# A routed-expert model on one core: slot table formed on TensorE, norm blocks that also transpose, streams that transpose their own input

**Profiler page.** The page is one execution under the profiler, slowest core; times in us unless marked ns, Lnnn a source line. Parts: engine busy times, 40 slices in busy tenths (PEclk is TensorE's granted clock), DMA queues, the critical chain, the costliest instruction groups (busy, mean ns, idle before and its releaser), DMA issues. The chain is left out here.

```text
span 4514.7 us, 52057 instructions
## 1 busy us (share of the span) xinstructions
PE 3520.9 (78%) x17658; PEld 2873.8 (64%) x17658; DVE 2716.2 (60%) x3483; ACT 2124.2 (47%) x2675; POOL 692.6 (15%) x308
## 2 busy tenths in 40 slices
PE   6767999836957999756987676699896887567987
PEld 5755776635746777534877455588775786356865
DVE  4657999755548999785455534444344564544545
ACT  3527999723427999664344102333233543024433
POOL 0015343400014344300001220000000010400000
PEclk9878999968978999878999778899998998788998
DMA  2018999821019999874110001111121210012222
GB/s 95 15 53 338 419 417 411 330 74 40 18 51 376 418 416 415 325 303 179 58 59 5 1 1 47 56 57 65 56 61 42 63 57 1 1 43 76 102 79 79
DMA packets 138621, 643.54 MB, mean 143 GB/s; under 512 B 22002, under 2 KB 34132, under 8 KB 74836
## 3 DMA queue, kind: packets, MB, share of 16 engines
q1 hardware_dynamic: 126340, 620.51, 35.8%
q0 software_dynamic: 10592, 16.81, 1.0%
q10 hardware_dynamic: 1536, 4.26, 0.2%
HBM read 636.87 MB, written 24.55 MB: 147 GB/s over the span
## 5 line engine op out<-in xcount | busy, mean ns | idle before, releaser
L1484 DVE TENSOR_TENSOR w_low<-w_raw,w_high 128x2048 fp32r<-128x2048 f32 x392 | 881.7, 2284 | 62.2 <-ACT w_high L1548 60.1
L1548 ACT CAST w_high<-w_raw 128x2048 fp32r<-128x2048 f32 x392 | 746.0, 1910 | 79.2 <-DMA w_raw<-in_moe_down_dram 40.6
L531 PE MATMUL banks<-w_high,x_high 128*128 128x512 f32 (+3 forms) x1324 | 522.0, 394 | 147.4 <-DVE w_low L452 118.8
L419 ACT CAST w_high<-w_raw 128x512 fp32r<-128x512 f32 (+3 forms) x321 | 190.5, 593 | 695.6 <-PE banks L531 623.1
L531 PE MATMUL banks<-w_low,x_high 128*128 128x512 f32 (+3 forms) x1324 | 505.8, 382 | 0.0
L531 PE MATMUL banks<-w_high,x_low 128*128 128x512 f32 (+3 forms) x1324 | 504.8, 381 | 0.0
L1388 PE MATMUL banks<-w_high,x_split 128*128 128x512 f32 x1024 | 418.1, 408 | 60.6 <-DVE w_low L1484 55.1
L1388 PE MATMUL banks<-w_low,x_split 128*128 128x512 f32 x1024 | 403.2, 394 | 0.0
L531 PEld LDWEIGHTS banks<-w_high,x_high 128*128 128x128 f32 x1324 | 256.8, 194 | 229.2 <-DVE w_low L452 152.9
L2472 PE MATMUL banks<-x_high,w_high 128*128 128x512 f32 (+1 forms) x1056 | 318.8, 356 | 37.8 <-DVE w_low L2512 37.8
L2472 PE MATMUL banks<-x_low,w_high 128*128 128x512 f32 (+1 forms) x1056 | 317.9, 355 | 0.0
(11 more groups left out here) (376 smaller groups left out, 6823.4 us busy)
## 6 DMA issues: line engine op xcount, KB each, us to landing
w_raw<-in_moe_gate_dram SPq DMA_DIRECT2D x132, 1024.0 KB, 10.6
w_raw<-in_moe_up_dram SPq DMA_DIRECT2D x132, 1024.0 KB, 10.2
w_raw<-in_moe_down_dram SPq DMA_DIRECT2D x132, 1024.0 KB, 10.9
w_raw<-in_w_ada_dram SPq DMA_DIRECT2D x48, 1024.0 KB, 10.6
w_raw<-in_ffn_w_up_dram SPq DMA_DIRECT2D x44, 1024.0 KB
w_raw<-in_ffn_w_down_dram SPq DMA_DIRECT2D x88, 256.0 KB, 2.7
w_raw<-in_w_cols_dram SPq DMA_DIRECT2D x48, 256.0 KB, 2.7
y<-expert_rows SPq DMA_DIRECT2D x8, 1024.0 KB, 8.9
```

The costliest lines, as they stand in the source:

```text
L419: act.copy(WS[0][:, rest % S, 0:w], W[:, rest, 0:w])
L531: ins_ = pe.matmul(psum_of(g), st[:, rest % S, a:b], mv[:, rest % S, x:y], start=start and first + second == 0, stop=stop and first == 1)
L1484: dve.tensor_tensor(WS[1][:, v % LOW, :], WR[:, v % RAW, :], WS[0][:, v % HIGH, :].bitcast(F32), ALU.subtract).then_inc(low, 1)
L1548: act.copy(WS[0][:, v % HIGH, :], WR[:, v % RAW, :]).then_inc(high, 1)
```

**Old kernel.**

| | before |
|---|---|
| median of 3 runs (lowest to highest) | 4522.56 us (4516.40 to 4523.04) |
| time of the profiled execution | 4516.56 us |
| its span in the profile | 4514.7 us |
| mean granted TensorE clock | 0.887 |
| PE busy | 3520.9 us (78%) |
| PEld busy | 2873.8 us (64%) |
| DVE busy | 2716.2 us (60%) |
| ACT busy | 2124.2 us (47%) |
| POOL busy | 692.6 us (15%) |

**Computes.**

```python
def first_block(h, ...):
    alpha = (2 * DEPTH) ** 0.25
    for i in range(2):
        y = swa_sink_gqa(h, ...) if i == 0 else mla(h, ...)      # project in, attend, project out
        h = layer_norm(alpha * h + y, ln_g[i, 0], ln_b[i, 0])
        y = hier_moe(h, ...)
        h = layer_norm(alpha * h + y, ln_g[i, 1], ln_b[i, 1])

def hier_moe(x, w_group, w_expert, w_gate, w_up, w_down):
    g_w, g_idx = lax.top_k(softmax(xt @ w_group), 1)             # 1 of 4 groups
    e_w, e_idx = lax.top_k(softmax(logits of that group), 2)     # 2 of its 8 experts
    weight = g_w * e_w / jnp.sum(e_w, -1, keepdims=True)
    order = jnp.argsort(expert)                                  # 1024 assignments by expert
    hid = silu(ragged_dot(xs, w_gate, sizes)) * ragged_dot(xs, w_up, sizes)
    return segment_sum(ragged_dot(hid, w_down, sizes) * weight, token)

def second_block(x, c, xc, ...):
    for layer in range(2):
        u = modulate(rmsnorm(x, norm_mix_g), sh1, sc1) @ w_in    # the same for xc
        x = x + g1 * (concat([gla, short_conv, neighbourhood]) @ w_out)
        h = modulate(rmsnorm(x, norm_ffn_g), sh2, sc2)
        x = x + g2 * conv_ffn(h)
    return rmsnorm(x, final_norm_g)
```

**Modification.** Three things. (1) `route`: VectorE makes two one-hot marks for each of eight groups of 128 assignments, and TensorE sums their outer products into the table in PSUM; no table in DRAM is left. The expert stage's buffers are made before `route`, which issues the first six weight loads (1 MB each), the first gather and the splitting of the first two loads. (2) `norm_turn` takes the place of `norm`, `transpose_rows`, the scale block, `split` (feed-forward) and `combine`: it works tile by tile, with a root for each, transposes each tile as soon as it is normalised, and where asked splits the transposed rows or multiplies the router logits; the gain and bias of the rows themselves are applied at the end by VectorE. (3) `fused_stream` takes the place of `transpose` + `stream` in the projections in and out and in the latent up-projections (now one stream for both), and in the mixers' output projection, where it loads the gates too. It splits each activation row once, keeps it, and runs the last four weight units tile by tile. Six more score buffers and a few tiles move to other memory.

```diff
@@ route (VectorE, TensorE, SyncE, GpSimd)
-                    pool.memset(sentinel[:, :], SENTINEL).then_inc(filled, 1)
-                    pool.wait_ge(table_filled, 16)
-                    pool.wait_ge(addressed, 2)
-                    for n in range(NT * 2):
-                        pool.indirect_dma_start(out=table, out_offset=..., in_=number[:, n:n + 1], ...)
+                    for n in range(NT * 2):
+                        if n >= 2:
+                            dve.wait_ge(placed, n - 1)
+                        dve.tensor_scalar(slot_mark[:, n % 2, :], iota, slot[:, n:n + 1], None, ALU.is_equal)
+                        dve.tensor_scalar(column_mark[:, n % 2, :], iota, column[:, n:n + 1], numbers[:, n:n + 1],
+                                          ALU.is_equal, ALU.mult).then_inc(marked, 1)
+                    for n in range(NT * 2):
+                        pe.wait_ge(marked, n + 1)
+                        pe.matmul(TABLE, slot_mark[:, n % 2, :], column_mark[:, n % 2, :], start=(n == 0),
+                                  stop=(n == NT * 2 - 1)).then_inc(placed, 1)
+                    for v in range(RAW):
+                        self.load_unit(sp, ex, layer, v, 0)
+                    self.gather(pool, ex)
@@ norm_turn (replaces norm, combine, the scale block, transpose_rows, split)
+                for t in range(n):
+                    statistics(t)
+                    if t >= 1:
+                        scale(t - 1)
+                scale(n - 1)
+                for i in range(len(items)):
+                    if by_dve[i]:
+                        evac(dve, i)
+                    if i >= 2 and "XS" in turn:
+                        lower(i - 2)
+                if finish:
+                    for t in range(n):
+                        dve.wait_ge(turned if turn else normed, t + 1)
+                        order.done(dve.tensor_tensor(tiles[t][1], tiles[t][1], finish[0], ALU.mult))
+                        order.done(dve.tensor_tensor(tiles[t][1], tiles[t][1], finish[1], ALU.add))
...
+                    for t in range(n):
+                        pe.wait_ge(normed, t + 1)
+                        for k in range(KD):
+                            ins_ = pe.transpose(self.ps[:, k, ...], tiles[t][1][:, k * P:(k + 1) * P], self.const("ident"))
+                        ins_.then_inc(turned, 1)
+                    if "logits" in turn:
+                        for k in range(KD):
+                            pe.wait_ge(out_v if by_dve[k] else out_a, count[k])
+                            for t in range(n):
+                                ins_ = pe.matmul(self.ps[:, 0, t * m:(t + 1) * m], turn["XT"][:, k, t * P:(t + 1) * P], w[:, k, :], ...)
@@ fused_stream on TensorE (replaces transpose + stream)
+                for p in ahead[0:2]:
+                    turn_piece(p)
+                for u, (c, i, k) in enumerate(units):
+                    if u >= U - AT_END:
+                        continue
+                    ready(u)
+                    for g in range(first_job[c], first_job[c + 1]):
+                        ins_ = products(u, g)
+                    ins_.then_inc(used, 1)
+                    for p in ahead[nxt:nxt + max(count, 1)]:
+                        turn_piece(p)
+                for g in range(first_job[C - 1], first_job[C]):
+                    for u in range(U - AT_END, U):
+                        ins_ = products(u, g)
+                    ins_.then_inc(last_done, 1)
@@ the mixers' output projection
-            self.gated_linear(layer, UG, UR, LR, MX, upd)
-                G = self.gates(ctx, f"g1_{layer}", layer, 2, 1 if last else 2)
-                self.stream(f"wout{layer}", MX[:, :, 0:upd * P], KD, [
+                self.gated_linear(layer, UG, UR, LR, ON, upd)
+                G, loads = self.gate_rows(ctx, layer, 2, 1 if last else 2)
+                self.fused_stream(f"wout{layer}", sources, upd * P, [
```

More of the change, by code:

```diff
@@ L42 @@
 PAIRS = EXPERTS // 2
+WUNIT = 2048
+ORDER = [(m, b, half) for m, b in ((0, 0), (1, 0), (2, 1), (0, 1), (1, 1), (2, 0)) for half in range(2)]
+RAW, HIGH, LOW = 6, 6, 4
 GLA_H, GLA_DK, GLA_DV, GLA_LR, CHUNK, GLA_TAU = 6, 32, 64, 16, 16, 16.0
@@ L538, in rows_block, with token_block @@
+    def token_block(self, src, n, tiles, ks, out, leave):
+        return (src, n, ks, [(t, out(t), leave(t)) for t in range(tiles)])
     def rows_block(self, src, n, tiles, out, leave):
@@ L957, in layer_norm @@
+    def layer_norm(self, name, i, j, XT=None, combine=None, XS=None, logits=None):
         with ExitStack() as ctx:
@@ L959, in layer_norm @@
             b = self.sbuf(ctx, "bias", [P, DM])
+            columns = self.sbuf(ctx, "columns", [P, 2, KD])
             row = lambda a: a[i, j:j + 1, :].broadcast_to([P, DM])
-            self.norm(name, [(self.H[:, t, :], self.H[:, t, :], g[:, :], b[:, :]) for t in range(NT)], "ln", LN_EPS,
-                      [(g[:, :], row(self.ins["ln_g"])), (b[:, :], row(self.ins["ln_b"]))])
+            turn = None
+            if XT is not None:
+                turn = {"XT": XT, "parts": [(0, NT, columns[:, 0, :], columns[:, 1, :])]}
+                if XS is not None:
+                    turn["XS"] = XS
+            if logits is not None:
+                turn["logits"] = logits
+            self.norm_turn(name, [(self.H[:, t, :], self.H[:, t, :]) for t in range(NT)], "ln", LN_EPS,
+                           ([] if logits is None else [logits[2]]) + [(columns[:, :, :], self.ins["ln_columns"][i, j]), (g[:, :], row(self.ins["ln_g"])),
+                            (b[:, :], row(self.ins["ln_b"]))], combine, (g[:, :], b[:, :]), turn)
     def transpose_rows(self, name, X, tiles, XT, scale=None, bias=None, at=0, beside=None):
@@ L983, in window_layer @@
                 QKV = self.sbuf(ctx, "qkv", [P, NT, 3 * BANK])
[L984 to L990, removed]
+                self.fused_stream("a_qkv", self.turned_rows(H, NT), T, [
+                    self.token_block(ins["a_w_in"][c], BANK, NT, range(KD),
+                                     lambda t, c=c: QKV[:, t, c * BANK:(c + 1) * BANK],
+                                     lambda t: ("copy", None)) for c in range(3)])
                 nh = A_HEADS + A_KV
@@ L1060, in out_projection @@
     def out_projection(self, name, O, w_dram):
-        with ExitStack() as ctx:
[L1063 to L1071, removed]
-        nc, ins, H = self.nc, self.ins, self.H
[L1075 to L1086, removed]
@@ new lines, in out_projection, with turned_rows, route_logits @@
+        self.fused_stream(name, self.turned_rows(O, NT), T, [
+            self.token_block(w_dram[c], BANK, NT, range(KD), lambda t, c=c: self.H[:, t, c * BANK:(c + 1) * BANK],
+                             lambda t: ("residual", ALPHA)) for c in range(2)])
+    def turned_rows(self, X, tiles):
+        return [("turn", [X[:, t, k * P:(k + 1) * P] for t in range(tiles)]) for k in range(KD)]
+    def route_logits(self, layer, LG):
+        n_log = GROUPS + EXPERTS
+        with ExitStack() as c2:
+            HT = self.sbuf(c2, "hT", [P, KD, T])
+            ring = self.sbuf(c2, "ring", [P, 1, KD * n_log])
+            w = ring[:, 0, :].rearrange("p (k n) -> p k n", k=KD)
+            self.layer_norm(f"r{layer}_ln", layer, 0, HT, None, None, (LG, w, (ring[:, 0, :], self.ins["router"][layer])))
@@ new lines, in expert_buffers @@
+    def expert_buffers(self, ctx, layer):
+        ex = {"sem": self.Sems(self, f"e{layer}")}
+        ex["raw_in"] = [ex["sem"](f"raw_in{r}") for r in range(RAW)]
+        for n in ("gathered", "high", "low", "listed"):
+            ex[n] = ex["sem"](n)
+        sb = lambda n, s, dt=F32: self.sbuf(ctx, n, s, dt)
+        ex["WR"] = sb("w_raw", [P, RAW, WUNIT])
+        ex["WS"] = [sb("w_high", [P, HIGH, WUNIT], F32R), sb("w_low", [P, LOW, WUNIT], F32R)]
+        ex["XG"] = sb("xg", [P, DM])
+        ex["HD"] = sb("hid", [CAP, 2, HID])
+        ex["REST"] = sb("rest", [P, 2, HID], F32R)
+        ex["HS"] = [sb(n, [P, 2, HID // P, P], F32R) for n in ("h_high", "h_low")]
+        ex["primer"] = sb("primer", [1, 1])
+        ex["gidx"] = sb("gidx", [P, 1], I32)
+        return ex
@@ new lines, in lower_unit, with gather @@
+    def lower_unit(self, dve, ex, v):
+        dve.tensor_tensor(ex["WS"][1][:, v % LOW, :], ex["WR"][:, v % RAW, :],
+                          ex["WS"][0][:, v % HIGH, :].bitcast(F32), ALU.subtract).then_inc(ex["low"], 1)
+    def gather(self, pool, ex):
+        pool.indirect_dma_start(out=ex["XG"][:, :], out_offset=None, in_=self.rows,
+                                in_offset=bass.IndirectOffsetOnAxis(ap=ex["gidx"][:, 0:1], axis=0),
+                                bounds_check=T - 1, oob_is_err=False).then_inc(ex["gathered"], 16)
@@ L1222, in _ @@
                     act.activation(e21[:, :], d21[:, :], ACT.Exp).then_inc(exp_2, 1)
+                    act.wait_ge(cleared, 6)
+                    for v in range(2):
+                        act.wait_ge(ex["raw_in"][v], 16)
```

(107 more changed lines are left out.)

544 lines of the change are left out of this document (417 added, 127 removed).

**Predicted.** The prediction took waiting between full stages, in a chain of closed blocks, as the time to win. Routings 58, modulated norms 42, mixers' outputs 46, first block's projections 42 and combine norms 10 sum to 198 us, so 4325 us; range 4245 to 4410.

**Outcome.** Faster: a run takes 4.3% less time than it did.

| | before | after |
|---|---|---|
| median of four runs (lowest to highest) | 4521.20 us (4516.40 to 4523.04) | 4325.58 us (4317.25 to 4329.92) |
| ratio to before, 95% interval | | 0.9567 (0.9549 to 0.9584) |
| span in the profile | 4514.7 us | 4328.1 us |
| mean granted TensorE clock | 0.887 | 0.899 |
| PE, DVE, ACT, POOL busy | 3520.9, 2716.2, 2124.2, 692.6 us | 3532.5, 2639.8, 2120.1, 624.3 us |

The account below looks back on a forecast made before the run.

Parts of the forecast that it names:

- the routing: Gap from last residual to first expert product, 101.6 us: about 29 us less, twice, 58 us in all.
- No engine is full where the change acts, and the full stages keep their length: Whole kernel: closed blocks leave engines waiting between full stages; inner loops keep their instructions, so only time between stages counts.
- The selection 16 us sooner per routing: Routing: with logits multiplied inside the norm's block, the router's selection begins about 16 us sooner than 46 us after the residual.
- One-hot marks on TensorE take 7 us where the scatter into DRAM took 13: Routing's token list: marks should take 7 us where scatter and read-back took 13.
- Loads and splits beside the selection, some 7 us per routing: Between token list and first expert product: loads and split done beside the selection take away some 7 us more.
- Modulated norms 8 us each, 13 with the split: the step that failed: Modulated norms, by tiles without scale block and second transpose: 8 us less, 13 without the split block; four give 42 us.
- Output projections of the mixers 46 us, first block's projections 42: Mixers' outputs: 20 to 26 us go per layer, 46 us for two; first block's projections and joined up-projections: some 42 us.
- Combine norms 10 us: Combine norms: little gain, 10 us, as VectorE now applies the bias that GpSimd added.
- The way to slower: Seven fused streams: interleaved transposes and splitting stall products, VectorE's work lengthens norms, 40 us each, about 4600 us; slower 0.04.

**Why the total came out as forecast although two terms did not.**

The change made the kernel faster, 4325.58 us against 4521.20 (ratio 0.9567, interval 0.9549 to 0.9584). The main cause is that the short closed stages between the full ones became shorter and fewer (67 blocks where there were 98; no engine enters a block before all have left the one ahead). Two groups carry it: the two routings, whose gap from the last residual to the first expert product fell from 101.6 to 57.6 us in the first layer and which gave 82 us together by the traces; and the projections that transpose their own input, which cost 78.7 us when put back alone. Five parts, each put back alone, add up to 176.5 of the 195.6 us. No run separates the closing of 31 blocks from the overlap within the joined ones; VectorE pauses for 0.8 to 1.1 us between the last work of a projection and the norm behind it, and from that an estimate for the closing alone is 25 to 34 us.

The forecast said 4325 us. That agreement is partly luck: the routing was put 24 us too low and the modulated norms 21 us too high, and 7 us net that came back elsewhere were not in the sum.

- **No engine is full where the change acts, and the full stages keep their length.** Held, with one exception. The first expert stage took about 523 us from its first product to its last work on TensorE, VectorE or ScalarE in both traces. Of the long stages the first feed-forward layer alone grew clearly, by 6.5 us.
- **The selection 16 us sooner per routing.** Mis-sized: 22.6 and 18.1 us by the traces. With norm, transposes and logits put back into three blocks the kernel took 40.1 us more, for both layers. The norm's block takes 21.7 us in the first layer and 24.8 in the second, where norm, transposes and logits in their three blocks took 44.7 and 42.8 us. The forecast left 30 us from the residual to the selection; it was 23.6 and 26.3, since the transposes start behind the first tile, the logits follow each column at once, and gain and bias run beside them; which of the three gave how much no run separates.
- **One-hot marks on TensorE take 7 us where the scatter into DRAM took 13.** Held: from the last column number to the list 7.4 us against 14.3. With the table alone put back in DRAM the kernel took 15.7 us more; by its trace the first product came 7.25 and 7.8 us later in the two layers, and 7.2 and 7.1 of that were left at the end of the expert stages.
- **Loads and splits beside the selection, some 7 us per routing.** Mis-sized: from the list to the first expert product 23.7 us became 12.1. With loads, gather and splits moved back the kernel took 18.1 us more. Of the 11.7 us about 2 are the clearing of buffers that no longer stands ahead of the gather (6.0 us from block start to gather before, 2.1 with the loads moved back and the clearing left early, but there the block begins 1.9 us later behind the list); the forecast had not counted it on its own.
- **Modulated norms 8 us each, 13 with the split: the step that failed.** This was to come from working tile by tile, without a block for the scale and a second one for transposes, and from splitting the transposed rows in the same block. The four norms gave 5.8, 5.7, 5.1 and 4.0 us; put back alone they cost 23.9. (The forecast put the first of them at 33 us before the change; the trace shows 32.3.) Of the 21 us that were missing, 6 belong to the split and 15 to the norm itself. The forecast took the split's passes for hidden work. They are passes of ScalarE and VectorE, and those two already bound the norm's block: around the first of the two norms with a split VectorE was busy for 23.2 us of the block's 27.4, where it had been 23.5 over all blocks, ScalarE 19.5 where it had been 14.5. Joining the split saved 1.7 and 2.3 us of the 5 forecast, little more than the pause between two blocks. The norm itself gained nothing from working by tiles: in the first modulated norm the six tiles' statistics and inverse roots took 11.5 us, and 9.5 us where all were taken at once, so the last scaled tile was ready 13.4 us after the first statistics where it had been 12.8. What was saved lies behind it: from there to the last transposed piece 6.9 us, 12.6 before, when the scale block and the second transposes stood there.
- **Output projections of the mixers 46 us, first block's projections 42.** Nearly held: 40.7 and 38.1 by the traces, 78.7 for both when undone.
- **Combine norms 10 us.** 12.0 by the traces, not undone. VectorE taking over GpSimd's bias, for which the forecast put so little, was no loss: gain and bias took 12.2 us with GpSimd and 10.0 without.
- **The way to slower**, 40 us lost in each fused stream: did not happen. Each ended sooner.

What is open: the 6.5 us that the first feed-forward layer lost. It took 386.9 to 387.8 us in each of the six kernels with one part undone, against 380.5 before, so none of these parts is its cause alone; no run isolated it.

**What to carry to other kernels.**

Count the time between full stages by a chain of landmarks (last result, list, first product) and not by busy shares: an early part of such a chain passes to the end almost whole even ahead of a stage whose transfers stand at 0.98 (7.2 of 7.25 us for the list in the first layer, 7.2 of 9.6 for loads and splits). Joining blocks pays where the joined work uses engines that idled (transposes on TensorE, loads, a table on TensorE), and hardly pays where it puts more passes on the engine that already sets the pace. When a total agrees with a forecast, undo the parts one by one: two wrong terms can cancel.

**What the runs showed of the hardware.**

With norm, transposes and logits put back into three blocks, VectorE's four gain products on 128x1024 float32 took 1.2, 1.2, 3.37 and 3.36 us; the first two began while no sum of GpSimd was running, the other two beside one. Each of the slow ones ended 1.1 us behind the GpSimd sum beside which it had begun, which is about what a gain product takes alone (1.23 us), as if it had waited for that sum to end. The last bias sum on VectorE did the same: 3.25 us beside GpSimd, 1.23 us in the changed kernel, where GpSimd adds nothing.

```profile
265.12 3.37 DVE L1126 TENSOR_TENSOR H<-H,gain 128x1024 f32<-128x1024 f32 x1
268.41 3.36 DVE L1126 TENSOR_TENSOR H<-H,gain 128x1024 f32<-128x1024 f32 x1
```

The Trainium skill, "SBUF — State Buffer", section "Who interferes with whom", says that a VectorE instruction with two inputs in SBUF, the on-chip memory in which these tiles lie, contends with a GpSimd instruction that reads it. The traces agree.

The same 64 logit products took 10.0 us at a granted clock of 0.72 in the first layer and 12.6 us at 0.58 in the second, so more of the second ran at the lower of the clock's two levels, 1.2 and 2.4 GHz. Stretches around them in the changed kernel (from and to, length, then the busy time and count of PE, PEld, DVE, ACT and POOL, granted clock, DMA share, GB/s):

```profile
265.00:277.00 12.00, 10.10 (x65) 9.90 (x64) 6.69 (x6) 5.74 (x9) 0.00 (x0) 0.72 0.01 1
...
1200.00:1214.00 14.00, 12.63 (x64) 12.52 (x64) 6.26 (x6) 5.65 (x9) 0.00 (x0) 0.58 0.01 2
```

In the kernel with the modulated norms put back the second layer's logits took 9.9 us at 0.73, so it is not a trait of the layer.

In a stretch of the first feed-forward layer TensorE is busy throughout at a granted clock of 1.00 in both traces, and yet fits 281 products into 48.4 us before and 276 after:

```profile
2911.00:2959.40 48.40, 48.40 (x281) 42.32 (x281) 22.20 (x29) 17.43 (x16) 0.00 (x0) 1.00 0.19 65
```

```profile
2740.68:2789.08 48.40, 48.40 (x276) 42.01 (x275) 21.80 (x29) 17.01 (x15) 0.00 (x0) 1.00 0.18 65
```

Neither the clock nor a wait explains it; what does was not tried.
